# Five weight splits of the output products moved from VectorE to GpSimd

## The chip, the cores and the metric

The kernel runs on the 8 cores of one Trainium2 chip. Every core runs the same program on its own 128 of the 1024 rows (row 8t + core), and no core talks to another. A time is that of the slowest core, in device microseconds, and what is compared is the median over the timed executions.

## The reference, cut to what matters

One layer of a hybrid block, all in float32, with 1024 rows of 1024 values. Ahead of the part that is changed stand the combined projection of the normed rows, the gated linear attention (branch a) and the stick-breaking attention (branch b). The change lies in the products that follow:

```
y_a    = (rmsnorm(o_a) * silu(gate_a)) @ w_out_gla      # "og"
y_b    = (o_b * silu(gate_b)) @ w_out_sb                # "ob"
merged = sigmoid(m_a) * y_a + sigmoid(m_b) * y_b
x      = x + merged @ w_out                             # "wo"
u      = rmsnorm(x) * g_ple
x      = x + sigmoid(u @ w_ple_gate) * (p @ w_ple)      # "pg" and "ple"
return rmsnorm(x) * g_final
```

Each of the four big matrices is 1024 x 1024 float32, 4 MB.

## The kernel before, in words

TensorE multiplies rounded operands ("float32r") here, so a float32 weight W goes in as two tiles: HIGH, W rounded, and LOW = W - HIGH. A product is three passes: high x high, high x low, low x high. The weights come from HBM in 106 pieces of 512 KB (128 partitions x 1024 values), in one fixed order, into a rotating set of RAW buffers. For each piece the same steps follow:

- SP issues the load, as soon as the piece that had the buffer before has been multiplied (`load`, L530). SP issues in order.
- ACT rounds RAW into HIGH (`high_parts`, L1079, recorded at L1077). It takes the pieces in order.
- DVE subtracts: LOW = RAW - HIGH, written over RAW (`low_part`, L590, recorded at L605; L595 and L601 where a gain is multiplied in). This is the split. It counts a semaphore up, `w_low_dve`, and waits ahead of each for ACT's count `w_high`.
- PE waits for the split (`is_split`, L668) and multiplies (`half_piece`, L703, recorded at L716): six matmuls of 512 columns for a piece of ob, og and wo.

`on_pool` (L163) says which pieces GpSimd splits instead; the counts of the two engines are then apart (`w_low_pool`), and PE waits for the one that it needs. Before, that is one piece, the first of all (qa 0).

A "piece" of ob, og, wo and pg holds a quarter of the 1024 input slices for one half of the output columns; ob 0 to ob 7 are the eight pieces of w_out_sb, and so on. Between the splits DVE does the elementwise work of the products: `on` (L622, L1726: branch a's norm and gate), `onT`, `mT` and `uT` (L1452: the low parts of transposed rows, read from PSUM), `mtmp` (L1735), `mrg` (L1739 and L1742: the merge of the branches, one half of the columns at a time) and `x` (L1748). The order in which DVE does all this is written out by hand (L1711 to L1757): `low_pieces(name, i)` makes every split up to that piece that has not been made yet and is DVE's. After the merge of the first half PE transposes it (L1046), ACT makes its high part and DVE its low part, and only then is wo started; the second half follows at L1053.

GpSimd (POOL) works early, on the norm of x and the parameters, and later scales eight slices of x, `hnf` (L657); behind the eighth it has nothing to do.

Of the kernel before, what the change touches and what calls it, by code (L numbers as in the profile page):

```python
# [52 lines left out]
def hybrid_block(nc, consts, x, x_own, p_own, g_mix, w_in, wk_t, w_alpha, b_alpha, g_gla_out, w_out_gla, w_out_sb,  # L53
# [42 lines left out]
    def ends_of(name):  # L96

        return [max(i for i, (_, c) in enumerate(HALF_ORDER[name]) if c == half) for half in range(2)]
# [38 lines left out]
    name_of = {n_: k for k, n_ in piece_of.items()}  # L137
# [23 lines left out]
    RAWS, HIGHS = 5, 4  # L161

    def on_pool(n):  # L163
        return name_of[n] == ("qa", 0)

    low_no, c_ = {}, {True: 0, False: 0}
    for n_ in split_pieces:
        c_[on_pool(n_)] += 1
        low_no[n_] = c_[on_pool(n_)]
# [12 lines left out]
    def take_slots(which, few, more, once):  # L182

        slot, turn_, before_, last, count = {}, {}, {}, {}, {}
        first = dict((n, few + i) for i, (n, _) in enumerate(more))
        for i, n in enumerate(which):
            s = i if i < few else first.get(n) or min(last, key=last.get)
            slot[n], turn_[n], before_[n] = s, count.get(s, 0), last.pop(s, None)
            count[s] = count.get(s, 0) + 1
            if name_of[n] not in once:  # L190
                last[s] = n
        return slot, turn_, before_

    first_gate = piece_of["gb", 0]
    raw_slot, raw_turn, raw_before = take_slots(list(range(len(pieces))), RAWS, MORE_RAWS,
                                                (("qb", 3), ("qb", 4), ("ple", 0), ("ple", 1)))
    high_slot, _, high_before = take_slots(split_pieces, HIGHS, MORE_HIGHS, (("ple", 0), ("ple", 1)))
    RAW_FREE, HIGH_FREE = dict(MORE_RAWS), dict(MORE_HIGHS)

# [97 lines left out]
    with ExitStack() as ctx:  # L297
# [181 lines left out]
        def rms_at(row):  # L479
            return [row in rows for rows in RMS_ORDER].index(True) + 1  # L480
# [11 lines left out]
        def gain_x(eng, ins_of, b):  # L492

            eng.wait_ge(gmix_in, 16)
            eng.wait_ge(rows_sq, b + 1)
            rows = xo[:, :] if b == ROW_OWN else xin[:, b, :]
            ins_of(rows, rows, gmix[:, :], ALU.mult).then_inc(x_gain[gain_by_pool(b)], 1)
# [92 lines left out]
        def low_part(eng, ins_of, n):  # L590

            eng.wait_ge(w_high, split_no[n] + 1)
            if name_of[n][0] == "pg":
                for part, scale in slice_gains(n):
                    ins = nc.vector.scalar_tensor_tensor(  # L595
                        out=LOW[raw_slot[n]][:, part], in0=raw(n)[:, part], scalar=scale, in1=HIGH[high_slot[n]][
                            :, part].bitcast(F32), op0=ALU.mult, op1=ALU.subtract)
                ins.then_inc(w_low[False], 1)
                return
            if name_of[n][0] == "wva":  # L600
                nc.vector.scalar_tensor_tensor(  # L601
                    out=LOW[raw_slot[n]][:, :], in0=raw(n)[:, :], scalar=gain_of(n), in1=HIGH[high_slot[n]][
                        :, :].bitcast(F32), op0=ALU.mult, op1=ALU.subtract).then_inc(w_low[False], 1)
                return
            ins_of(LOW[raw_slot[n]][:, :], raw(n)[:, :], HIGH[high_slot[n]][:, :].bitcast(F32),  # L605
                   ALU.subtract).then_inc(w_low[on_pool(n)], 1)

        def low_parts(eng, ins_of, pool, done, upto):

            for n in range(done[0], upto + 1):  # L610
                if n in split_no and on_pool(n) == pool:
                    low_part(eng, ins_of, n)
            done[0] = max(done[0], upto + 1)
# [11 lines left out]
        @block.gpsimd  # L625
        def _(pool):
            g = nc.gpsimd
            done = [0]

            def low_pieces(name, i):  # L630
                low_parts(pool, g.tensor_tensor, True, done, piece_of[name, i])

            g.memset(epsc[:, :], EPS).then_inc(eps_set, 1)
            g.memset(walp_raw[:, :], 0.0).then_inc(alpha_clear, 1)
            g.memset(AT[:, :], 0.0).then_inc(at_clear, 1)
            for b in (1, 3, 5):
                gain_x(pool, g.tensor_tensor, b)
            pool.wait_ge(params_in, 112)
            g.tensor_scalar(wlr[:, :, HI, :], wlr_raw[:, :, :], 1.0, 1.0, ALU.mult, ALU.mult).then_inc(wlr_part, 1)
            pool.wait_ge(wlr_part, 1)  # L640
            g.tensor_tensor(wlr[:, :, LO, :], wlr_raw[:, :, :], wlr[:, :, HI, :].bitcast(F32), ALU.subtract
                            ).then_inc(wlr_part, 1)
            gain_x(pool, g.tensor_tensor, 6)
            gain_x(pool, g.tensor_tensor, ROW_OWN)
            low_pieces("qa", 0)
            g.tensor_scalar(walp[:, :], walp_raw[:, :], 1.0, 1.0, ALU.mult, ALU.mult).then_inc(alpha_part, 1)
            pool.wait_ge(alpha_part, 1)
            last = slice(LR_C, LR_ROWS)
            g.tensor_tensor(walp[last, :], walp_raw[last, :], walp[last, :].bitcast(F32), ALU.subtract).then_inc(
                alpha_part, 1)  # L650
            pool.wait_ge(alpha_part, 2)
            pool.wait_ge(rows_rstd, rms_at(NB - 1))
            for k in range(KD):

                pool.wait_ge(xs_in[k % 2], 16 * (k // 2 + 1))
                rs = small[:, RS:RS + NB].rearrange("p (b o) -> p b o", o=1).to_broadcast([P, NB, P])
                g.tensor_tensor(hnf[k % 2][:, :, :], hnf[k % 2][:, :, :], rs, ALU.mult).then_inc(hn_scaled, 1)  # L657

        @block.tensor
        def _(pe):  # L660
# [1141 lines left out]
def build_program(shapes):  # L1802
    nc = bass.Bass("TRN2", target_bir_lowering=False)
    args = [nc.dram_tensor(f"in_{n}", s, F32, kind="ExternalInput").ap() for n, s in shapes]
    rows = dict(shapes)["x_own"]
    out = nc.dram_tensor("out_rows", rows, F32, kind="ExternalOutput").ap()
    hybrid_block(nc, *args, out)
    return nc
# [26 lines left out]
```

## Time and profile before

| | us |
|---|---|
| median of 3 runs | 428.83 (427.54 to 428.91) |
| the profiled execution | 426.66 |
| its span on the slowest core, core 4 | 424.8 |
| spans of the eight cores | 421.2 to 424.8 |
| mean granted clock, cores 4, 5, 7 | 0.990, 0.987, 0.991 |
| mean granted clock, the other five | 0.994 to 0.995 |
| PE busy | 388.7 (92%) |
| DVE busy | 244.7 (58%) |
| ACT busy | 230.5 (54%) |
| POOL busy | 37.1 (9%), last at 317.4 |
| chain that ended last | PE 76%, DMA 9%, DVE 5%, ACT 5% |

The shares are averages over the whole span. From the start to 350 us PE is nearly always busy; from 350 us on, where ob, og, wo and pg are multiplied, it is not (7.41 of the 10 us from 350 to 360, 7.16 from 380 to 390), and DVE is (9.83 and 6.96; 10.00 from 390 to 400). The rows further below are all from the profiled execution, and from core 4 where nothing else is said.

### The profile page before, as it was taken

The numbers are of one execution on the slowest core, as the hardware profiler recorded it, in microseconds if no ns is written. First come the engines' busy times: TensorE is split into PE (matmuls) and PEld (weight loads), VectorE is DVE, ScalarE is ACT, GpSimd is POOL, SyncE is SP. The second block draws the span as 40 slices with busy tenths as digits, with TensorE's granted clock in tenths as the row PEclk, the third lists the DMA queues.
The fourth block names the chain that finished last, engine by engine and source line by source line (L and its number), as shares of the span: only waits on it lengthen the run. The fifth ranks groups of instructions, "written<-read, shape, count | busy, mean of one in ns | idle before, by whom it ended". The sixth has DMA issues, their size and how long they took to land.

```text
span 424.8 us, 6500 instructions; the slowest of 8 cores (421.2 to 424.8 us)
## 1 busy us (share of the span) xinstructions
PE 388.7 (92%) x2238; PEld 338.7 (80%) x2238; DVE 244.7 (58%) x304; ACT 230.5 (54%) x361; POOL 37.1 (9%) x25
## 2 busy tenths in 40 slices
PE   0699999999999999999999999999999997977982
PEld 0676888888889878998988988989999986755771
DVE  2488596675927613557555394412224479777984
ACT  2798747335626604578664263323135596646674
POOL 4574000000000010000001010100110000000000
PEclk9999999999999999999999999999999998999997
DMA  7992611304668960004216565740468799999801
GB/s 171 331 239 77 173 49 39 111 2 133 197 198 230 319 166 0 2 4 147 59 41 177 204 214 157 253 135 14 148 176 307 234 230 299 268 300 303 251 13 49
DMA packets 38675, 68.17 MB, mean 160 GB/s; under 512 B 5298, under 2 KB 18098, under 8 KB 38644
## 3 DMA queue, kind: packets, MB, share of 16 engines
q1 hardware_dynamic: 38356, 67.51, 54.0%
q8 instruction: 18, 0.29, 0.3%
q10 hardware_dynamic: 288, 0.26, 0.2%
q14 instruction: 13, 0.11, 0.1%
HBM read 67.24 MB, written 0.52 MB: 160 GB/s over the span
## 4 chain that ended last, share of the span: by engine, by line
PE 76%; DMA 9%; DVE 5%; ACT 5%; issue 4%; SPq 1%; ACTq 0%; DVEq 0%
PE psT L959 12%; PE psC L693 7%; PE psT L970 7%; PE psA L929 7%; PE psA L819 6%; PE psB L819 5%; PE psB L929 5%; PE psB L716 5%; PE psB L980 3%; DMA xin<-in_x 3%; PE psA L991 3%; DMA RAW<-in_w_out_gla 2%; DMA RAW<-in_w_ple_gate 2%; DVE LOW L605 2%; PE psC L891 2%
## 5 line engine op out<-in xcount | busy, mean ns | idle before, releaser
L605 DVE TENSOR_TENSOR LOW<-RAW,HIGH 128x1024 fp32r<-128x1024 f32 x73 | 87.3, 1232 | 19.8 <-ACT HIGH L1077 19.2
L1077 ACT ACTIVATE HIGH<-RAW 128x1024 fp32r<-128x1024 f32 x74 | 75.1, 1055 | 23.0 <-DMA RAW<-in_w_in 6.0
L959 PE MATMUL psT<-WT,hnh 128*128 128x512 f32 (+1 forms) x192 | 50.0, 347 | 0.0
L657 POOL TENSOR_TENSOR hnf<-hnf,small 128x1024 f32<-128x1024 f32 x8 | 15.2, 1897 | 265.2 <-DMA hnf<-in_x 265.2
L959 PEld LDWEIGHTS psT<-WT,hnh 128*128 128x128 f32 x192 | 34.0, 189 | 4.5
L959 PE MATMUL psT<-WT,hnl 128*128 128x512 f32 (+1 forms) x96 | 33.3, 347 | 0.0
L1452 DVE TENSOR_TENSOR ahl<-psT,ahh 128x512 fp32r<-128x512 f32 x8 | 5.5, 692 | 45.5 <-ACT ahh L1077 45.5
L929 PE MATMUL psA<-HT,QP 128*128 128x512 f32 (+1 forms) x144 | 29.4, 358 | 0.9 <-DVE QP L1452 0.9
L1653 DVE TENSOR_TENSOR_SCAN T<-T,T 128x1024 f32<-128x1024 f32 (+7 forms) x8 | 11.1, 1387 | 32.5 <-ACT T L1311 32.5
L693 PE MATMUL psC<-HIGH,hTo 128*128 128x512 f32 x96 | 28.8, 399 | 0.5 <-DVE LOW L605 0.5
L929 PEld LDWEIGHTS psA<-HT,QP 128*128 128x128 f32 x144 | 23.9, 189 | 5.0 <-issue 1.3
L929 PE MATMUL psB<-HT,QP 128*128 128x384 f32 (+2 forms) x144 | 25.5, 331 | 0.0
L929 PEld LDWEIGHTS psB<-HT,QP 128*128 128x128 f32 x144 | 22.9, 189 | 1.0
L819 PE MATMUL psA<-HT,HIGH 128*128 128x512 f32 x64 | 21.5, 417 | 0.0
L819 PE MATMUL psB<-HT,HIGH 128*128 128x512 f32 x64 | 21.0, 408 | 0.0
L970 PE MATMUL psT<-ATl,hnh 128*128 128x256 f32 (+2 forms) x64 | 20.3, 317 | 0.0
L970 PE MATMUL psT<-ATh,hnh 128*128 128x256 f32 (+2 forms) x64 | 20.3, 317 | 0.0
L970 PE MATMUL psT<-ATh,hnl 128*128 128x256 f32 (+2 forms) x64 | 20.2, 316 | 0.0
L693 PEld LDWEIGHTS psC<-HIGH,hTo 128*128 128x128 f32 x96 | 17.1, 188 | 3.8 <-issue 0.7
L959 PEld LDWEIGHTS psT<-WT,hnl 128*128 128x128 f32 x96 | 18.1, 188 | 2.0
L1077 ACT ACTIVATE ahh<-psT 128x512 fp32r<-128x512 f32 x8 | 4.8, 594 | 27.4 <-PE psT L970 27.4
L1681 DVE TENSOR_SCALAR wh<-psT,gain 128x512 f32<-128x512 f32 x8 | 6.0, 748 | 18.2 <-PE psT L959 18.2
(238 smaller groups left out, 883.2 us busy)
## 6 DMA issues: line engine op xcount, KB each, us to landing
RAW<-in_w_in SPq DMA_DIRECT2D x64, 512.0 KB, 6.5
xin<-in_x SPq DMA_DIRECT2D x8, 512.0 KB, 11.9
RAW<-in_wk_t SPq DMA_DIRECT2D x8, 512.0 KB, 4.9
hnf<-in_x SPq DMA_DIRECT2D x8, 512.0 KB, 6.4
RAW<-in_w_out_sb SPq DMA_DIRECT2D x8, 512.0 KB, 7.9
RAW<-in_w_out_gla SPq DMA_DIRECT2D x8, 512.0 KB, 9.6
RAW<-in_w_out SPq DMA_DIRECT2D x8, 512.0 KB, 8.3
RAW<-in_w_ple_gate SPq DMA_DIRECT2D x8, 512.0 KB, 7.9
```

The lines of the kernel that those rows point to most:

```text
L605: ins_of(LOW[raw_slot[n]][:, :], raw(n)[:, :], HIGH[high_slot[n]][:, :].bitcast(F32), ALU.subtract).then_inc(w_low[on_pool(n)], 1)
L657: g.tensor_tensor(hnf[k % 2][:, :, :], hnf[k % 2][:, :, :], rs, ALU.mult).then_inc(hn_scaled, 1)
L693: mm = t.matmul(out_, lhs[:, a, k, :], weight(n, b, o + c * BANK, BANK), start=k == 0 and (a, b) == PASSES[0], stop=k == slices - 1 and (a ...
L716: mm = t.matmul(part_of(part)[:, :], lhs[:, a, k, :], weight(n, b, j * BANK + c0 - c * BANK, width), start=k == 0 and (a, b) == PASSES[0], ...
L819: mm = t.matmul(at(("k", h))[:, half * BANK:(half + 1) * BANK], weight(n, a, k * P, P), HT[:, 4 * half:4 * half + 4, b, k, :], start=k == ...
L929: mm = t.matmul(z_of(g, max(g + 1, 2))[:, j * P:e * P], QP[:, g, a, k, :], HT[:, j:e, b, k, :], start=k == 0 and (a, b) == PASSES[0], stop ...
L959: mm = t.matmul(at((name, k))[:, (g - 4 * half) * P:BANK], h_, WT[:, g:4 * half + 4, j, b, :], start=j == 0 and (a, b) == PASSES[0], stop= ...
L970: mm = t.matmul(at(("ah", k))[:, c:w], h_, (ATl if b == LO else ATh)[:, j * w + c:(j + 1) * w], start=j == 0 and (a, b) == PASSES[0], stop ...
L980: mm = t.matmul(at("o_b")[:, h * P:(h + 1) * P], wh[k % 2][:, h, :], raw(n)[:, h * P:(h + 1) * P], start=k == 0 and h % 4 == 0, stop=k == ...
L991: mm = t.matmul(at("o_a")[:, h * DV:(h + 1) * DV], (ahl if a == LO else ahh)[k % 2][:, h, :], weight(n, b, h * DV, DV), start=k == 0 and h ...
L1077: return s.activation(out_, in_, ACT.Copy, scale=scale)
L1653: v.tensor_tensor_scan(y[:, ::-1], a[:, ::-1], y[:, ::-1], 0.0, ALU.add, ALU.add).then_inc(cum, 1)
```

## The change

GpSimd makes the splits of ob 5, og 2, og 5, wo 1 and wo 5, behind its last `hnf`. It waits, as DVE did, for ACT's count ahead of each. VectorE leaves these five out and is otherwise in the same order; ACT, PE and SP have the same instructions in the same order, and PE waits for GpSimd's count before the five products.

```diff
     def on_pool(n):
-        return name_of[n] == ("qa", 0)
+        return name_of[n] in (("qa", 0), ("ob", 5), ("og", 2), ("og", 5), ("wo", 1), ("wo", 5))
...
                 g.tensor_tensor(hnf[k % 2][:, :, :], hnf[k % 2][:, :, :], rs, ALU.mult).then_inc(hn_scaled, 1)
+            low_pieces("wo", 5)
```

On POOL the five stand at the end of its program; they are ob 5, og 2, og 5, wo 1 and wo 5 in this order:

```order
 L657 TENSOR_TENSOR hnf_157<-hnf_157,small 128x1024
 L657 TENSOR_TENSOR hnf_158<-hnf_158,small 128x1024
+L605 TENSOR_TENSOR LOW_72<-RAW_58,HIGH_81 128x1024
+L605 TENSOR_TENSOR LOW_65<-RAW_51,HIGH_85 128x1024
+L605 TENSOR_TENSOR LOW_67<-RAW_53,HIGH_80 128x1024
+L605 TENSOR_TENSOR LOW_73<-RAW_59,HIGH_83 128x1024
+L605 TENSOR_TENSOR LOW_65<-RAW_51,HIGH_79 128x1024
 L297 UNCONDITIONAL_BRANCH
```

They are added behind the last instruction that POOL had, and nothing of POOL's stands behind them.

On DVE before, from og 2 to the low part of the second half of the merge (the L605 rows are og 2, og 3, og 4; og 5, og 6; og 7, wo 0; wo 1, wo 2):

```order
L605 TENSOR_TENSOR LOW2_65<-RAW2_51,HIGH8_85 128x1024
L605 TENSOR_TENSOR LOW8_71<-RAW8_57,HIGH1_78 128x1024
L605 TENSOR_TENSOR LOW3_66<-RAW3_52,HIGH2_79 128x1024
L1739 TENSOR_TENSOR mrg_172<-psA,ma_s_166 128x512
L1742 TENSOR_TENSOR mrg_172<-mrg_172,mtmp_173 128x512
L605 TENSOR_TENSOR LOW4_67<-RAW4_53,HIGH3_80 128x1024
L605 TENSOR_TENSOR LOW0_63<-RAW0_49,HIGH4_81 128x1024
L1452 TENSOR_TENSOR mT_182<-psT1,mT_182 128x512
L605 TENSOR_TENSOR LOW7_70<-RAW7_56,HIGH5_82 128x1024
L605 TENSOR_TENSOR LOW9_72<-RAW9_58,HIGH0_77 128x1024
L1739 TENSOR_TENSOR mrg_172<-psA,ma_s_166 128x512
L1742 TENSOR_TENSOR mrg_172<-mrg_172,mtmp_173 128x512
```

The same stretch now, up to the low part of the second half:

```order
L605 TENSOR_TENSOR LOW3_66<-RAW3_52,HIGH2_79 128x1024
L1740 TENSOR_TENSOR mrg_172<-psA,ma_s_166 128x512
L1743 TENSOR_TENSOR mrg_172<-mrg_172,mtmp_173 128x512
L605 TENSOR_TENSOR LOW0_63<-RAW0_49,HIGH4_81 128x1024
L1453 TENSOR_TENSOR mT_182<-psT1,mT_182 128x512
L605 TENSOR_TENSOR LOW7_70<-RAW7_56,HIGH5_82 128x1024
L605 TENSOR_TENSOR LOW9_72<-RAW9_58,HIGH0_77 128x1024
L1740 TENSOR_TENSOR mrg_172<-psA,ma_s_166 128x512
L1743 TENSOR_TENSOR mrg_172<-mrg_172,mtmp_173 128x512
L605 TENSOR_TENSOR LOW1_64<-RAW1_50,HIGH7_84 128x1024
L1453 TENSOR_TENSOR mT_182<-psT0,mT_182 128x512
```

og 2, og 5 and wo 1 are gone from DVE; og 3, which stands ahead of the first row, and all others keep their place (the line numbers below the new line are one higher).

## Rows read from the trace of the kernel before

**Rows 1.** PE's waits, 354 to 400 us: waited for, us, times, longest.

```profile
PE psA L716 <- DVE LOW L605: 3.5, 4, 1.5
PE psC L716 <- DVE LOW L605: 2.9, 2, 1.5
PE psB L716 <- DVE LOW L605: 2.1, 1, 2.1
```

**Rows 2.** DVE's timeline from 355 us: start, us, instruction, count, idle before.

```profile
355.83 1.23 DVE L1726 TENSOR_TENSOR on<-on,ga_s 128x1024 f32<-128x1024 f32 x1 [0.17 <-DVE on L622]
356.97 5.76 DVE L605 TENSOR_TENSOR LOW<-RAW,HIGH 128x1024 fp32r<-128x1024 f32 x5
365.53 1.29 DVE L1452 TENSOR_TENSOR onT<-psT,onT 128x512 fp32r<-128x512 f32 x2 [2.80 <-ACT onT L1077]
...
369.00 1.28 DVE L1735 TENSOR_TENSOR mtmp<-psB,mb_s 128x512 f32<-128x512 f32 x2
370.20 3.49 DVE L605 TENSOR_TENSOR LOW<-RAW,HIGH 128x1024 fp32r<-128x1024 f32 x3
374.67 0.69 DVE L1739 TENSOR_TENSOR mrg<-psA,ma_s 128x512 f32<-128x512 f32 x1 [0.98 <-PE psA L716]
...
376.08 2.35 DVE L605 TENSOR_TENSOR LOW<-RAW,HIGH 128x1024 fp32r<-128x1024 f32 x2
380.31 0.69 DVE L1452 TENSOR_TENSOR mT<-psT,mT 128x512 fp32r<-128x512 f32 x1 [1.88 <-ACT mT L1077]
...
385.42 2.35 DVE L605 TENSOR_TENSOR LOW<-RAW,HIGH 128x1024 fp32r<-128x1024 f32 x2
389.66 0.69 DVE L1452 TENSOR_TENSOR mT<-psT,mT 128x512 fp32r<-128x512 f32 x1 [1.89 <-ACT mT L1077]
390.26 8.03 DVE L605 TENSOR_TENSOR LOW<-RAW,HIGH 128x1024 fp32r<-128x1024 f32 x7
```

**Rows 3.** POOL's groups: shapes, count, busy us and mean ns, idle before.

```profile
L497 POOL TENSOR_TENSOR xo<-xo,gmix 128x1024 f32<-128x1024 f32 x1 | 2.5, 2468 | 2.1 <-ACT junk L1102 2.1
L605 POOL TENSOR_TENSOR LOW<-RAW,HIGH 128x1024 fp32r<-128x1024 f32 x1 | 2.4, 2378 | 0.8 <-ACT HIGH L1077 0.8
```

**Rows 4.** DVE and POOL side by side on core 4, timelines near 246 us.

```profile
245.85 1.22 DVE L1701 TENSOR_TENSOR gb_s<-psC,gb_s 128x1024 f32<-128x1024 f32 x1
246.98 2.25 DVE L605 TENSOR_TENSOR LOW<-RAW,HIGH 128x1024 fp32r<-128x1024 f32 x1
...
246.25 1.90 POOL L657 TENSOR_TENSOR hnf<-hnf,small 128x1024 f32<-128x1024 f32 x1 [13.49 <-DMA hnf<-in_x]
```

**Rows 5.** The same stretch on core 2, DVE and then POOL.

```profile
246.62 4.05 DVE L605 TENSOR_TENSOR LOW<-RAW,HIGH 128x1024 fp32r<-128x1024 f32 x2
...
247.26 2.34 POOL L657 TENSOR_TENSOR hnf<-hnf,small 128x1024 f32<-128x1024 f32 x1 [14.49 <-DMA hnf<-in_x]
```

**Rows 6.** ACT's timeline: the roundings that the five splits and pg 2 wait for.

```profile
353.16 1.99 ACT L1077 ACTIVATE HIGH<-RAW 128x1024 fp32r<-128x1024 f32 x2
...
367.23 5.80 ACT L1077 ACTIVATE HIGH<-RAW 128x1024 fp32r<-128x1024 f32 x6
...
380.10 4.84 ACT L1077 ACTIVATE HIGH<-RAW 128x1024 fp32r<-128x1024 f32 x5
...
399.62 1.33 ACT L1077 ACTIVATE HIGH<-RAW,ple_gain 128x512 fp32r<-128x512 f32 x2
400.85 0.57 ACT L1077 ACTIVATE uT<-psT 128x512 fp32r<-128x512 f32 x1
```

**Rows 7.** The chain that ended last, in og: start, us, what.

```profile
371.56 3.02 PE psA L716 x12
...
377.44 1.63 PE psA L716 x6
```

**Rows 8.** Loads of pg's pieces: count, KB, median us from issue to landing.

```profile
RAW<-in_w_ple_gate SPq DMA_DIRECT2D x8, 512.0 KB, 7.9
```

**Rows 9.** Core 4, one stretch: length, PE, PEld, DVE, ACT, POOL busy, PEclk, DMA, GB/s.

```profile
358.60:362.00 3.40, 3.40 (x9) 2.65 (x9) 3.40 (x4) 2.12 (x2) 0.00 (x0) 0.50 0.98 333
```

## The prediction

> **What bounds the kernel now.** I read the page's slices first: up to 350 us PE never waits for long, so only the tail is in play. There I read PE's waits [rows 1]: from 354 to 400 us it stands still for 8.5 us in seven waits, and each ends with one of DVE's splits. The reader is to see that loads are not named there. DVE's timeline [rows 2] says why the splits are late: DVE has one order for everything, so og 5's split, whose weights were rounded long before, waits behind the merge of the first half, wo 1's behind the second merge, and the last seven splits run one behind the other from 390.26 to 398.29 (390.26 + 8.03). Behind them stands the sum `x`, and behind that the rest of the kernel. In such a row a split takes (8.03 - 1.22) / 6 = 1.135 us. So on paper five splits off DVE are worth up to 5.7 us.
>
> **What POOL pays and what it holds.** POOL's one split of this shape took 2.38 us, another two-operand row of POOL 2.47 [rows 3]. The question is what DVE does meanwhile. On core 4 [rows 4] POOL worked from 246.25 to 248.15. DVE's multiply of `gb_s`, which has one operand in PSUM, ran beside it in its usual 1.22. The split behind it, with RAW and HIGH both in SBUF, took 2.25 instead of 1.22 and ended at 249.23, 1.08 behind POOL's end. On core 2 [rows 5] POOL came in the middle of the first of two splits: it took 2.34 where the undisturbed one takes 1.90, so it began to work at 247.70, 0.14 before that split's end (246.62 + 1.22 = 247.84), and the two splits ended at 250.67, 1.07 behind POOL's 249.60. So the two engines take turns on something that an instruction of POOL and one of DVE with two SBUF operands both need; who waits gets the next turn; DVE instructions that read one operand from PSUM need no turn.
>
> The Trainium skill ("SBUF — State Buffer", Who interferes with whom) says that DVE with two SBUF inputs and a GpSimd instruction that reads SBUF share a read port, and that the one which has it keeps it for its whole instruction. These rows agree for the 1.90 us of `hnf`, which has one full operand; that a split with two full operands holds for all its 2.38 no row shows, and by a hold of only 1.9 the sum is the third case below.
>
> I take the whole 2.38: [rows 4] show the hold lasting as long as the instruction. The bounds are 1.9 and 2.47.
>
> **The change, step by step** (before, now; core 4).
>
> *ob 5.* ACT has rounded it at 354.21 (353.16 + 1.05) [rows 6]; POOL has it from about 354.3 to 356.7. DVE's scaling of `on` is in its way: two SBUF operands, due at 355.83, and now done at 356.7 + 1.08 = 357.78 instead of 357.06 [rows 2]. All splits of ob behind it are 0.72 later, and so is PE's longest wait, the 2.1 of [rows 1]. The split that DVE no longer makes gives nothing back: DVE waits 2.80 for `onT` there, which PE sets. Up to og 1 all is +0.72.
>
> *og 2 and og 5.* og 2 is rounded at 368.29 + 0.72 = 369.01. DVE makes og 1 until 369.08 (an instruction starts 1.22 - 1.135 = 0.08 before the one ahead of it ends, and `mtmp` starts at 369.00), now 369.80, so POOL works from 369.66 to 372.04; `mtmp` (PSUM) runs beside it. og 3 is held up: done at 372.04 + 1.08 = 373.12. og 5 is the fourth of the six roundings from 367.23, each (5.80 - 1.06) / 5 = 0.95 behind the other, so ready at 371.13 + 0.72 = 371.85; POOL gets its turn behind og 3, 373.0 to 375.4, and og 4 on DVE is done at 376.45, where it was done at 373.69 (370.20 + 3.49). That is 2.76 later. In return og 5 is ready when PE has done og 4, where before it came at 377.30 (376.08 + 1.22). Six matmuls are 3.02 - 1.63 = 1.39 [rows 7]. Before, the merge's low part `mT` came 380.31 - 377.30 = 3.01 behind og 5's split; now it comes 1.39 + 3.01 behind og 4's: 380.85, **+0.54**. The merge itself (376.5 to 377.9) and og 6 (to 379.1) are done by then.
>
> *wo 1 and wo 5.* og 7's split ends 0.60 + 1.22 behind `mT`: 382.67. wo 1, the first rounding behind `mT`, is ready at 381.15 + 0.54 = 381.69, so POOL works from 382.53 to 384.91 and wo 0 on DVE is done at 385.99, against 383.27 (380.31 + 0.60 + 1.14 + 1.22). wo 5, the fifth rounding, is ready at 384.94 + 0.54 = 385.48 and has POOL from 385.85 to 388.23. The merge's multiplication (PSUM) runs beside it; its addition, two SBUF operands, ends at about 388.8, against 385.50. PE starts a product 377.44 - 377.30 = 0.14 behind its split [rows 7] and does wo 0 and wo 1 until 385.99 + 0.14 + 2.78 = 388.9, so the merge is just in time. Before, `mT` came 389.66 - 386.64 = 3.02 behind wo 1's split; now 1.39 + 3.02 behind wo 0's: 390.40, **+0.74**.
>
> *The end.* Behind `mT` DVE has six splits instead of seven: 0.74 - 1.135 = **-0.4** at `x`. PE's last wo product is 0.74 later, and the transposes of `u` with it, to about 400.4; ACT takes them at 400.85 - 0.4, so this is hidden by a few hundredths, and uncovered it makes the sum 0 to +0.3 instead of -0.4. SP's queue: pg 2 is loaded where wo 0 lay, which PE now leaves at 387.6; with 7.9 for a load [rows 8] it is there at 395.5, and ACT wants it at 399.2 [rows 6]. pg 3 and the others stand behind it on SP and are wanted later still. ACT's order is unchanged, and POOL has nothing else to do.
>
> The sum is -0.4 on the profiled execution: 426.66 becomes 426.3. Five instructions went from an engine that needs 1.135 us for each to one that holds up the first for 2.38. With 2.47 the four turns on the path add 4 x 0.09: 0. I take -0.2, the middle. The median of the runs, 428.83, lies 2.2 above the profiled execution; the difference carries over: **428.6 us, no change that a measurement can tell** (about 0.3%, 1.3 us, is what it can).
>
> **The rivals.**
>
> *Faster: no turns.* The splits run side by side, as POOL's own early split did (its row has no sign of a wait). Then PE loses its waits before og 5 and wo 1, 1.5 each (the longest of [rows 1]), some 0.3 before og 2, and the last run on DVE is 1.135 shorter: -4.4, 424.4 us. For it: no row shows two splits meeting. Against it: [rows 4, 5] show a split and a POOL instruction in turn, on two cores.
>
> *Slower: the clock.* Behind PE's wait of 2.1 before ob 3 the granted clock of core 4 was 0.50 from 358.6 to 362.0 [rows 9], the lower of the two levels (1.2 of 2.4 GHz); what PE did before was to wait. That costs up to 3.4 / 2 = 1.7 us of matmuls. Now there is a wait before wo 0: PE ends og 7 at about 382.67 + 0.14 + 1.39 = 384.2 and gets wo 0 at 386.1, 1.9 us, longer than any behind 360 us before (1.5). If the clock falls there too, wo 0 and wo 1 are on the path to `mT` at half speed, and the sum is -0.4 + 1.7 = +1.3, or up to +1.8 with POOL at 2.47: 430.4 us. It decides from the point where the slowest core shows a second stretch at 0.50 between 384 and 390. Against it: waits of 1.5 there left the clock at 1.00 on this core.
>
> *Slightly faster: a hold of 1.9.* If POOL gives the turn back after 1.9 us, each of the four turns on the path is 0.48 shorter and the first delay 0.24 instead of 0.72. The four make -1.9 on the sum, -2.3: 426.5 us.
>
> **How the numbers follow.** Turns of the whole 2.38, clock as before: 0.60. No turns: 0.09. A short hold: 0.09. A second fall of the clock: 0.22. The likeliest case has 427.4 to 429.9 for its own range: 2.47 at the top and tighter handovers at the bottom, and runs of before lie 1.4 apart. The range of all, with the clock's 430.4 inside and the short hold's 426.5 at its edge: 426.5 to 430.8. Faster by over 0.3%: the two cases, with little from the first, 0.20. Slower: most of the clock's and some of the first, 0.24. Within: 0.56.
>
> **What will show it.** Right: POOL has five L605 rows of about 2.4 to 3.3 us (a wait included); DVE's L605 has 68 rows, and og 3, og 4 and wo 0 take 2.2 to 3.5 us where 1.22 was usual; the addition at L1743 beside wo 5 takes about 2; `mtmp` and the merge's multiplication beside POOL take their usual time; PE waits longer before ob 3 (2.8), og 4 and wo 0, and no longer before og 5 and wo 1; the seven splits at the end are six. Wrong: DVE's rows all at 1.22 (no turns; then the gain must be there), a POOL row of 1.9 between two DVE splits, or a POOL row that starts only when DVE is idle. The forecast as a whole is wrong if the slowest core differs from before by over 1.3 us with the clock as before.

## The result: slower, by the clock

The changed kernel takes 431.79 us (median of 7 runs, 430.76 to 433.44) against 428.83 (427.54 to 430.92, as many runs), a ratio of 1.0067 (1.0041 to 1.0094): slower by 3.0 us, outside the predicted range. In its profiled execution, 431.16 us, the cores span 423.1 to 429.6, and the mean granted clock is 0.983 to 0.991, where it was 0.987 to 0.995.

The page after: busy time, the row of the granted clock in 40 slices, and the two groups of splits (columns as before).

```profile
PE 391.3 (91%) x2238; PEld 341.1 (79%) x2238; DVE 249.1 (58%) x299; ACT 230.3 (54%) x361; POOL 52.2 (12%) x30
...
PEclk9999999999999999999999999999999997998997
...
L605 DVE TENSOR_TENSOR LOW<-RAW,HIGH 128x1024 fp32r<-128x1024 f32 x68 | 87.7, 1323 | 19.5 <-ACT HIGH L1078 18.8
...
L605 POOL TENSOR_TENSOR LOW<-RAW,HIGH 128x1024 fp32r<-128x1024 f32 x6 | 16.4, 2743 | 60.1 <-ACT HIGH L1078 60.1
```

DVE makes 68 splits and POOL five more, as meant. But DVE is not less busy, 249.1 us where it was 244.7: its splits now take 1.32 on the mean, waits for a turn included. And the row of the clock has dips near 360 and 390 us, of the 40 slices' 34th and 37th.

DVE's and then POOL's timeline after, core 4, to be read against [rows 2].

```profile
357.39 2.74 DVE L1727 TENSOR_TENSOR on<-on,ga_s 128x1024 f32<-128x1024 f32 x1 [0.17 <-DVE on L622]
...
373.04 1.28 DVE L1736 TENSOR_TENSOR mtmp<-psB,mb_s 128x512 f32<-128x512 f32 x2
374.24 5.60 DVE L605 TENSOR_TENSOR LOW<-RAW,HIGH 128x1024 fp32r<-128x1024 f32 x2
...
384.23 0.69 DVE L1453 TENSOR_TENSOR mT<-psT,mT 128x512 fp32r<-128x512 f32 x1 [1.86 <-ACT mT L1078]
384.84 4.55 DVE L605 TENSOR_TENSOR LOW<-RAW,HIGH 128x1024 fp32r<-128x1024 f32 x2
...
390.10 2.08 DVE L1743 TENSOR_TENSOR mrg<-mrg,mtmp 128x512 f32<-128x512 f32 x1
...
395.46 0.69 DVE L1453 TENSOR_TENSOR mT<-psT,mT 128x512 fp32r<-128x512 f32 x1 [2.15 <-ACT mT L1078]
396.07 6.89 DVE L605 TENSOR_TENSOR LOW<-RAW,HIGH 128x1024 fp32r<-128x1024 f32 x6
...
356.69 2.37 POOL L605 TENSOR_TENSOR LOW<-RAW,HIGH 128x1024 fp32r<-128x1024 f32 x1 [37.95 <-ACT HIGH L1078]
372.47 6.28 POOL L605 TENSOR_TENSOR LOW<-RAW,HIGH 128x1024 fp32r<-128x1024 f32 x2 [13.42 <-ACT HIGH L1078]
385.56 2.75 POOL L605 TENSOR_TENSOR LOW<-RAW,HIGH 128x1024 fp32r<-128x1024 f32 x1 [6.80 <-ACT HIGH L1078]
389.00 2.62 POOL L605 TENSOR_TENSOR LOW<-RAW,HIGH 128x1024 fp32r<-128x1024 f32 x1 [0.69 <-ACT HIGH L1078]
```

These are the forecast turns: og 3 and og 4 take 5.60 together, wo 0 ends at 389.39 (384.84 + 4.55), 1.08 behind POOL's 388.31, and the run at the end has six splits. `mtmp`, with an operand in PSUM, keeps its time.

PE after, core 4: its waits from 354 to 400 us as in [rows 1], then the product of wo 0 with the idle time before it, then two stretches of the clock as in [rows 9].

```profile
PE psB L717 <- DVE LOW L605: 3.6, 1, 3.6
PE psC L717 <- DVE LOW L605: 3.2, 2, 1.8
PE psA L717 <- DVE LOW L605: 3.1, 3, 1.5
...
389.64 0.47 PE L717 MATMUL psC<-HIGH,mT 128*128 128x512 f32 x1 [1.81 <-DVE LOW L605]
...
360.05:366.88 6.83, 5.46 (x13) 4.38 (x14) 4.63 (x5) 2.12 (x2) 0.00 (x0) 0.50 0.87 292
390.77:394.18 3.41, 3.41 (x11) 2.51 (x10) 2.54 (x2) 0.00 (x0) 0.85 (x1) 0.50 0.76 235
```

Here is the loss. PE's wait before ob 3 is 3.6 instead of 2.1, and from 360.05, while PE still waits (to 361.42), the clock is at its lower level for 6.8 us; PE's wait before wo 0 is new, 1.81, and behind it comes a second stretch at 0.50. A stretch at 0.50 is called a fall from here on. All eight cores have a fall in ob (three before), seven have one in wo (none before). A fall is 3.4 us long, but on cores 0 and 4, the two slowest, the one in ob has 6.8.

To compare cores I cut the end of the kernel at DVE's rows: from the start of `obT`'s low part to the end of `on` (S1), then to the starts of `onT`'s low part (S2), of the first `mT` (S3), of the second (S4) and of `x` (S5). They agree between cores to some hundredths, so what a fall costs is read off. In us, "/" parts cores without and with a fall (the kernels below the second row are those of the experiments):

| kernel | S1 | S2 | S3 | S4 | S5 |
|---|---|---|---|---|---|
| before | 9.13 | 6.94 / 8.49 | 14.77 | 9.34 | 8.55 |
| after | 9.90 (10.3 to 10.7 on cores 0, 2, 4) | - / 8.28 to 9.43 | 14.65 | 9.69 / 11.23 | 7.42 |
| memset, no reads | 9.13 | 6.95 / 8.49 | 12.4 | 7.63 | 7.42 |
| after, waits filled | 9.90 (10.5, 11.3 on two) | 6.9 | 14.65 | 9.7 (9.8 on three) | 7.42 |
| og 5, wo 1 first | 9.13 | 6.9 / 8.49 | 12.98 | 7.6 | 8.55 |
| reads alone | 9.5 to 10.4 | 6.9 / 8.48 | 16.72 | 11.35 | 8.55 |
| late wo 0, wait 1.68 | 9.13 | 6.94 / 8.49 | 14.75 | 9.55 | 8.55 |
| late wo 0, wait 1.88 | 9.13 | 6.94 / 8.50 | 14.77 | 9.75 / 11.29 | 8.55 |

In two groups of the runs below the granted clock was at 0.81, not 0.50, for stretches of up to 54 us on every kernel profiled: where the kernel before took 440.72 us no time is used, only stages of single cores, and where it took 430.02 (7 to 15 us at 0.81 from about 345) the times are read as ratios.

Without falls the five stages differ by +0.77 - 0.04 - 0.12 + 0.35 - 1.13 = -0.2 (S2 from the filled kernel). A fall of 3.4 us costs 1.55 (1.34 on core 1, where it began in the wait), the 6.8 us of cores 0 and 4 cost 2.5.

### The profile page after: what moved, and what is told of

It reads as the page before. It is cut to its first block, busy times and chain, and to the rows that moved or that the text cites. A ratio compares the mean times of both kernels' runs of the same rounds, so it can differ in the third digit from the quotient of the medians.

```text
span 429.6 us, 6500 instructions; the slowest of 8 cores (423.1 to 429.6 us)
## 1 busy us (share of the span) xinstructions
PE 391.3 (91%) x2238; PEld 341.1 (79%) x2238; DVE 249.1 (58%) x299; ACT 230.3 (54%) x361; POOL 52.2 (12%) x30
## 4 chain that ended last, share of the span: by engine, by line
PE 78%; DVE 5%; DMA 5%; SPq 5%; issue 3%; ACT 2%; POOL 1%; DVEq 0%; ACTq 0%; POOLq 0%
PE psT L960 12%; PE psT L971 7%; PE psC L694 7%; PE psA L930 7%; PE psB L717 6%; PE psA L820 5%; PE psB L820 5%; PE psB L930 5%; PE psB L981 3%; SPq L525 3%; PE psC L717 3%; DVE LOW L605 3%; PE psA L992 3%; DMA RAW<-in_w_out_sb 3%; PE psC L892 2%
## 5 line engine op out<-in xcount | busy, mean ns | idle before, releaser
L605 DVE TENSOR_TENSOR LOW<-RAW,HIGH 128x1024 fp32r<-128x1024 f32 x68 | 87.7, 1323 | 19.5 <-ACT HIGH L1078 18.8
L657 POOL TENSOR_TENSOR hnf<-hnf,small 128x1024 f32<-128x1024 f32 x8 | 16.2, 2022 | 265.2 <-DMA hnf<-in_x 265.2
L605 POOL TENSOR_TENSOR LOW<-RAW,HIGH 128x1024 fp32r<-128x1024 f32 x6 | 16.4, 2743 | 60.1 <-ACT HIGH L1078 60.1
```

## Experiments

Theory A: the turns give back what DVE sheds, and the falls behind PE's longer waits make the loss. Theory B: the turns make it. Theory C, later: the falls need GpSimd's work, not the wait. Ratios are to the kernel before, run on the same chip beside each kernel; what 1 us is in them is 0.0023. Not all the kernels ran on one chip.

**Without reads.** For the five pieces of GpSimd:

```diff
+            if on_pool(n) and name_of[n][0] != "qa":
+                nc.gpsimd.memset(LOW[raw_slot[n]][:, :].bitcast(F32), 0.0).then_inc(w_low[True], 1)
                 return
             ins_of(LOW[raw_slot[n]][:, :], raw(n)[:, :], HIGH[high_slot[n]][:, :].bitcast(F32),
```

> The changed kernel, but GpSimd writes the five low parts with one memset each instead of a subtraction: it reads nothing from SBUF and VectorE still sheds the five splits (the low parts of these five pieces are left out). Theory A (the turns give back what VectorE sheds, and the +3 us come from the falls of the granted clock behind PE's longer waits): without turns VectorE's splits behind ob 2 keep 1.2 us, the stage to on is 9.1 again instead of 9.9, the waits before og 4 and wo 0 go, and the time is 4.4 below the kernel before: 424.4 us (424 to 425.3), with no fall between 380 and 395. Theory B (handing work to GpSimd late costs by itself, by the order of PE and of the loads, whatever GpSimd does): as the changed kernel, 431 to 432 us.

422.58 us where the kernel before has 427.86, 0.9879 (0.9837 to 0.9921): the time is below my range of 424 to 425.3, which I had counted from 428.83. DVE and POOL on core 0:

```profile
370.76 2.35 DVE L608 TENSOR_TENSOR LOW<-RAW,HIGH 128x1024 fp32r<-128x1024 f32 x2
...
371.81 0.95 POOL L606 MEMSET LOW<- 128x1024 f32 x1 [1.89 <-ACT HIGH L1081]
```

A memset in the middle of two splits leaves them at 2.35. S3 and S4 are 2.3 and 2.1 shorter than in the changed kernel without falls: that is what the turns cost it. Five falls in ob as with the old wait of 2.1, none in wo.

**Idle products in the waits.** They write to a PSUM bank that is free there. The second kernel is the kernel before, with 7 ahead of ob 3 and 5 each ahead of og 5, og 7, wo 1 and wo 3.

```diff
+                for _ in range(times):
+                    t.matmul(at(name)[:, 0:BANK], obT[:, HI, 0, :], obT[:, HI, 0:4, :], start=True, stop=True)
...
+                keep_busy(("onT", 0), {3: 11}.get(i, 0))
                 half_piece("ob", i, obT)
...
+                keep_busy(("mT", 1), {4: 5, 7: 5}.get(i, 0))
                 half_piece("og", i, onT)
...
+                keep_busy(("mT", 0), {0: 6, 3: 5}.get(i, 0))
                 half_piece("wo", i, mT)
```

> The changed kernel, with idle products on PE (nobody reads them) in its five longest waits: 11 before ob 3, 5 each before og 4, og 7 and wo 3, 6 before wo 0, at 0.23 us each. VectorE, GpSimd and all turns stay as they are. Theory A (the clock makes the +3): no fall between 355 and 395 on any core, the stage to onT 7 us instead of 8.5 and that to the second mT 9.7 instead of 11.2, time 428.7 us (428 to 429.5), 3 below the changed kernel. Theory B (the turns make it, the clock only follows): VectorE's row is what is waited for, so the time stays at 431 to 432 us with the clock at 1.0 throughout.

> The kernel before, with idle products on PE in its waits: 7 before ob 3, 5 each before og 5, og 7, wo 1 and wo 3. Theory A: on the kernel before three of the eight cores had one fall of the clock, worth 1.5 us each, the slowest core among them; without it 427.3 us (427 to 428), a gain of 0.8 to 1.8. Theory B: 428.8, no change.

427.48 us, 0.9978 (0.9949 to 1.0006), and 426.53, 0.9964 (0.9939 to 0.9988): no core of either has a fall between 355 and 395. Core 4 of the first, columns as in [rows 9]:

```profile
355.00:395.00 40.00, 36.30 (x161) 28.08 (x160) 34.87 (x30) 24.44 (x28) 14.10 (x5) 1.00 0.94 295
```

Both times are half a us below my ranges, and the kernel before is 1.0 lower here as well. So of the 0.0067 the falls are 0.0067 + 0.0022 = 0.0089 (3.8 us) in the changed kernel, less the 0.0036 (1.5 us) that the kernel before pays for its own. The remaining 0.0014 (0.6 us) has an interval of about 0.004 and is no measured difference.

On two cores of the filled kernel S1 was longer still. Core 4: ScalarE's roundings (the first row waits for ob's load, the second begins with ob 5), POOL, and the scaling of `on`.

```profile
353.40 1.07 ACT L1085 ACTIVATE HIGH<-RAW 128x1024 fp32r<-128x1024 f32 x1 [2.13 <-DMA RAW<-in_w_out_sb]
355.27 2.00 ACT L1085 ACTIVATE HIGH<-RAW 128x1024 fp32r<-128x1024 f32 x2
...
356.46 2.42 POOL L605 TENSOR_TENSOR LOW<-RAW,HIGH 128x1024 fp32r<-128x1024 f32 x1 [38.29 <-ACT HIGH L1085]
...
356.60 3.36 DVE L1734 TENSOR_TENSOR on<-on,ga_s 128x1024 f32<-128x1024 f32 x1 [0.17 <-DVE on L622]
```

Where the loads of ob run late, POOL takes its turn 0.14 ahead of `on`, which then pays 2.1 instead of the usual 0.8.

**One operand, and four or one of the five.** The first kernel reads RAW alone; the others have a shorter list.

```diff
+            if on_pool(n) and name_of[n][0] != "qa":
+                nc.gpsimd.tensor_scalar(LOW[raw_slot[n]][:, :], raw(n)[:, :], 0.0, 1.0, ALU.mult, ALU.mult).then_inc(w_low[True], 1)
...
-        return name_of[n] in (("qa", 0), ("ob", 5), ("og", 2), ("og", 5), ("wo", 1), ("wo", 5))
+        return name_of[n] in (("qa", 0), ("og", 2), ("og", 5), ("wo", 1), ("wo", 5))
...
+        return name_of[n] in (("qa", 0), ("ob", 5))
```

> The changed kernel, but GpSimd writes the five low parts by an instruction that reads one operand from SBUF instead of two (RAW times 0; the low parts of these five pieces are left out). Theory A1 (any GpSimd instruction that reads SBUF makes VectorE's two-operand instructions take turns, for as long as it lasts): an instruction of some 1.2 us holds half as long as the subtraction's 2.4, so of the 5.2 us between the kernels with and without reads about half is left: 425 to 426.5 us, and VectorE's splits before og 4 and wo 0 take 1.7 to 2.3. Theory A2 (only GpSimd instructions with two operands take turns): as with the memsets, 422.6 us, all splits at 1.2.

424.10 us, 0.9899 (0.9844 to 0.9954). On core 0:

```profile
370.94 1.05 POOL L606 TENSOR_SCALAR LOW<-RAW 128x1024 fp32r<-128x1024 f32 x1 [1.29 <-ACT HIGH L1081]
...
369.85 3.21 DVE L608 TENSOR_TENSOR LOW<-RAW,HIGH 128x1024 fp32r<-128x1024 f32 x2
```

The pair ends at 373.06, 1.07 behind POOL's 371.99, the same handover. So A1 in the mechanism; it lasts only 1.05, most of it beside DVE's waits (S3 12.35, S4 8.30), and the time came out 0.9 below my lower end. On core 5 PE once waited 1.87 in wo, and a fall of 3.4 us began behind it.

> The changed kernel without ob 5 on GpSimd: og 2, og 5, wo 1 and wo 5 alone. Theory A: the stage to on is 9.1 as before, PE waits 2.1 before ob 3, and the clock falls there on some of the cores alone; the turns of og and wo stay (stages of 14.7, 9.7 and 7.4 without falls, 1.5 more for a fall behind the wait before wo 0). By these the part up to the result is 71.0 without falls and 72.5 with the one in wo, against 71.6 and 73.1 of the kernel before: 427.5 to 430 us, about as the kernel before. Theory B (each turn adds to the time, four fifths of the +3 are left): 431.2 us whatever the clock does.

> The kernel before with ob 5 alone on GpSimd. Theory A: the stage to on is 9.9 instead of 9.1, PE's wait before ob 3 grows from 2.1 to 2.9, and with it the fall of the clock in ob comes on all eight cores instead of some (to onT 8.3 to 8.5 us); og and wo as before, with waits of 1.5 and no fall. So 0.8 above the slowest cores of the kernel before, 428.7 us where that has 427.9, at most 430. Theory B (the turn alone): the 0.8 as well, but the granted clock in ob as on the kernel before, on three or so of the cores.

429.54 us, 1.0032 (1.0005 to 1.0058): six cores with a fall in ob, six in wo, and not the same six. And 429.59, 1.0031 (0.9993 to 1.0070): S1 9.90, and PE's wait of 2.9 brings a fall in ob on five cores, not on all eight as I expected. The first loses a little; for the second the interval allows no change. A's stages hold: without ob 5 S3 to S5 are those of the changed kernel, and S1 is 9.13.

**The price of the turns by themselves.** The kernel before, with five unneeded subtractions on POOL, which PE waits for ahead of pg 0.

```diff
+            for j, (name, i) in enumerate((("ob", 5), ("og", 2), ("og", 5), ("wo", 1), ("wo", 5))):
+                pool.wait_ge(w_low[True], 1 + j)
+                pool.wait_ge(w_high, split_no[piece_of[name, i]] + 1)
+                g.tensor_tensor(gp[:, :], ggla[:, :], ggla[:, :], ALU.subtract).then_inc(w_low[True], 1)
...
+                    pe.wait_ge(w_low[True], 6)
```

> The kernel before with all its splits on VectorE, and besides five subtractions on GpSimd that nobody needs (two operands from SBUF, at the times at which the changed kernel has its five). It tells the price of the turns by themselves. Theory A: each holds VectorE by up to 2.2 us: the stage to on 9.9, that to the first mT 14.8 + 3 to 3.5, that to the second mT 9.3 + 2 to 3, and falls of the clock behind the longer waits: 433 to 437 us. Theory B (a hold costs only what the changed kernel is slower by): 429 to 431.

435.04 us where the kernel before has 430.02, 1.0096 (1.0061 to 1.0130): S3 and S4 longer by 2.0 each. B falls: five turns cost 4 to 5 us, and DVE's five splits are worth about as much (5.2 without reads). These subtractions read one tile twice and last 1.90 where they wait for nothing; the real splits last 2.38, so their turns cost no less. But PE waited 1.95 before wo 1 here, and no core had a fall behind it, though theory A expected one. Product and clock on core 0:

```profile
396.79 0.47 PE L721 MATMUL psC<-HIGH,mT 128*128 128x512 f32 x1 [1.95 <-DVE LOW L605]
...
392.00:400.00 8.00, 4.85 (x22) 3.62 (x22) 6.02 (x6) 1.97 (x3) 1.90 (x1) 1.00 0.85 205
```

So I asked whether the wait makes the fall.

**Which wait brings the fall.** VectorE makes unneeded subtractions ahead of wo 0's split; GpSimd has no late work.

```diff
+                if c == 1:
+                    low_pieces("og", 7)
+                    v.tensor_tensor(gp[:, :], ggla[:, :], ggla[:, :], ALU.subtract)
+                    v.tensor_tensor(res[:, 0:832], ggla[:, 0:832], ggla[:, 0:832], ALU.subtract)
-                low_pieces(*(("og", 4), ("wo", 0))[c])
+                low_pieces(*(("og", 4), ("wo", 1))[c])
```

First came this kernel without the line `low_pieces("og", 7)`, two kernels with one wait filled alone, and one with POOL's unneeded subtractions at wo 1 and wo 5 alone.

> The kernel before, GpSimd without late work; VectorE makes two subtractions that nobody needs (2.05 us together) ahead of wo 0's split, and wo 1's split stands ahead of the second merge. PE's waits are then nearly those of the changed kernel: 1.5 before og 5, 1.4 before og 7, 1.8 before wo 0, none before wo 1. Without a fall the stage to the second mT is 9.4 us as in the kernel before. Theory A (the wait brings the fall): a fall between 383 and 392 on most cores, that stage 10.9 on them, and the time 1 to 1.5 above the kernel before. Theory C (it needs GpSimd's work): no fall there on any core, and the time of the kernel before within 0.4.

The work stood ahead of og 7's split instead (that line was missing), so PE waited 3.4 there: of cores 2 and 3 one had a fall behind it (S4 11.25), one none (9.71). Inconclusive.

> The changed kernel with six idle products on PE in its wait before wo 0 alone. Theory A: no fall in wo, the stage to the second mT 9.7 on all cores, the falls in ob stay on nearly all: 1.5 below the changed kernel, 430.2 us where the kernel before has 428.8 (about 1.003 of it). Theory C: the falls in wo stay, 1.0067.

> The changed kernel with eleven idle products on PE in its wait before ob 3 alone. Theory A: no fall in ob, the stage to onT 6.9 on all cores; the falls in wo stay on most: 1.5 to 2.5 below the changed kernel, 0.999 to 1.003 of the kernel before. A rival: the fall is only put off and comes behind og 7 or wo 0 on all eight cores, with another stretch of it in og: 1.0067.

With wo 0's wait filled, S4 was 9.67 to 9.74 on all eight cores, and falls of 3.4 us behind ob 3's wait stayed on four; with ob 3's filled, falls in wo stayed on four (S4 11.2 to 11.3).

> The kernel before with all its splits on VectorE, and two subtractions on GpSimd that nobody needs, at the times of wo 1 and wo 5 alone. PE's waits become 1.3 before wo 0 and 1.95 before wo 1, the stage to the second mT 11.35 without a fall, ob and og as in the kernel before: 2.0 above it, 1.0047 of it. Theory A: the longer waits bring a fall there on most cores, 12.9 for that stage, 1.008. If there is none again, a wait of 1.95 alone doesn't bring the fall.

Behind the wait of 1.96 before wo 1 the clock fell on cores 0, 1 and 3 and not on core 2. The same wait, then, with and without a fall. Two more kernels, on another chip:

> The kernel before, GpSimd without late work; VectorE makes two subtractions that nobody needs (2.05 us together) between og 7's split and wo 0's, and wo 1's split stands ahead of the second merge. PE waits 1.8 before wo 0 and not before wo 1, as in the changed kernel; without a fall the stage to the second mT is 9.3 to 9.6 us. Theory A (the wait brings the fall): a fall behind that wait on most cores, the stage 10.9 to 11.1 on them, 1.0 to 1.5 above the kernel before. Theory C (it needs GpSimd's work): no fall there on any core, the time of the kernel before within 0.4.

> The changed kernel with idle products in two waits alone, eleven before ob 3 and six before wo 0; its waits of 1.4 before og 4, og 7 and wo 3 stay empty. Theory A (those two waits bring the falls): no fall between 355 and 395, stages of 6.9 to onT and 9.7 to the second mT, and the ratio that all fillers together gave, 0.998 (0.995 to 1.001). If the falls only move on to the waits of 1.4: 1.002 to 1.007.

The second: 429.14 us, 0.9993 (0.9960 to 1.0026), no fall on any core between 355 and 395. So these two waits carry the loss, to within the interval; those of 1.4 bring no fall. The first: 428.75 us, 0.9995 (0.9963 to 1.0026), no fall behind wo 0, but the wait was 1.68, not 1.81. So 0.2 us more of the same work:

> As the run with VectorE's extra work ahead of wo 0's split, with that work 0.2 longer: PE waits 1.38 before og 7 and about 1.88 before wo 0, where the changed kernel has 1.38 and 1.81, and GpSimd has no late work. Without a fall the stage to the second mT is 9.7 us. Theory A (the wait brings the fall): a fall between 384 and 395 on most cores, 11.2 for that stage, 1 to 1.5 above the kernel before. Theory C (it needs GpSimd's work beside it): no fall there on any core, the time of the kernel before within 0.6.

429.84 us, 1.0047 (1.0020 to 1.0073). Product and clock, of the shorter wait (core 1 of the run before) and of the longer (core 0 of this one):

```profile
384.49 0.47 PE L716 MATMUL psC<-HIGH,mT 128*128 128x512 f32 x1 [1.68 <-DVE LOW L605]
...
382.80:392.00 9.20, 6.36 (x29) 4.80 (x29) 8.24 (x10) 4.98 (x7) 0.00 (x0) 1.00 0.90 250
```

```profile
381.94 0.52 PE L716 MATMUL psC<-HIGH,mT 128*128 128x512 f32 x1 [1.89 <-DVE LOW L605]
...
382.20:385.60 3.40, 3.40 (x9) 2.64 (x9) 3.05 (x4) 0.00 (x0) 0.00 (x0) 0.50 0.61 188
```

Five of eight cores fell, at 1.55 each. Theory C falls: a wait made by DVE alone does it. What decides on one core, and why GpSimd's subtractions alone made 1.95 without a fall, stays open. The kernels with 1.68 and with 1.88 ran on different chips, so a share of the chip in that difference is not excluded.

**Better orders.** The waits before og 5 and wo 1 can go without a second engine: the first kernel moves these splits ahead of the merges, the second also og 7 and wo 3 ahead of `mT`, the third and fourth also (fourth: with og 5 and wo 1 alone) `on` behind ob 5's split.

```diff
-                low_pieces(*(("og", 4), ("wo", 0))[c])
+                low_pieces(*(("og", 5), ("wo", 1))[c])
...
-                low_pieces(*(("og", 6), ("wo", 2))[c])
+                low_pieces(*(("og", 7), ("wo", 3))[c])
...
-            low_pieces("ob", 2)
+            low_pieces("ob", 5)
```

> The kernel before, with og 5's split ahead of VectorE's first merge instead of behind it, and wo 1's ahead of the second: the same engine, no turns. Both theories say that PE's waits of 1.5 before og 5 and wo 1 go, while each merge comes 1.14 later and its transposes wait: PE reaches the transposes 1.5 earlier and waits for the merge, so each half gains 1.5 less what the later merge takes, 0.4 to 1.5: 426 to 428 us, a gain of 1 to 3. A rival: the merge is the longest way to mT, and the move costs 1.14 for each half: 431 us.

> The kernel with og 5 and wo 1 ahead of the merges on VectorE (424.3 us), and besides og 7 and wo 3 ahead of mT's low parts instead of behind them: VectorE stands idle there for 1.1 and 1.0, while it waits for ScalarE's rounding of mT. Expected: PE's waits of 1.35 before og 7 and 1.2 before wo 3 go, the second mT is up to 1.3 earlier, and the run of splits at the end is six instead of seven, 1.13 shorter: 421.5 to 423 us. A rival: mT is held up by the splits by as much, and nothing is gained: 424.3.

> The kernel with og 5, og 7, wo 1 and wo 3 moved ahead (424.0 us), and besides VectorE's scaling of on, 3.1 us in all, behind the splits of ob 3 to ob 5 instead of ahead of them. By the clock: PE's wait of 2.1 before ob 3 goes, and with it every fall of the clock in ob; onT's transposes wait for on alone and come up to 2 us earlier. By the loads: DMA is busy without a gap from 345 to 395 us in that kernel, and the last weights (pg) come too late on some cores already, so what PE gains before them is waited for again: 423 to 424. With room in the loads 421.5 to 422.5.

> The kernel with og 5 and wo 1 alone ahead of the merges (424.3 us), and besides the scaling of on behind the split of ob 5. By the clock and the chain: no wait before ob 3, no fall in ob, onT earlier by up to 2, so 422 to 423. By the loads: what is gained in ob is waited for at the last weights, 423.5 to 424.3.

In turn 424.26 us, 0.9905 (0.9876 to 0.9935); 423.95, 0.9892 (0.9859 to 0.9925); 427.20 where before has 430.02, 0.9918 (0.9888 to 0.9947); 425.89, 0.9883 (0.9854 to 0.9912). By the ratios all beat the kernel before by 3.5 to 5 us, and so the changed one, but not each other. The second missed its 421.5 to 423 and came out near its rival's 424.3; the third and fourth took longer than expected, the third by its ratio too, so what moving `on` gains is not shown. The first gains 1.8 in S3 and 1.7 in S4, more than my 0.4 to 1.5: DVE had stood idle for 0.98 ahead of the merge [rows 2], so the split that moved there took little from it. The second has shorter stages still (S4 6.54, S5 7.41) and waits later, here on core 4:

```profile
393.31 2.59 ACT L1077 ACTIVATE HIGH<-RAW,ple_gain 128x512 fp32r<-128x512 f32 x4 [2.60 <-DMA RAW<-in_w_ple_gate]
```

On this core, the slowest, pg's loads are what is waited for next. The fourth takes S1 and S2 together from 16.07 to 14.8 to 15.0 on seven cores, with no wait before ob 3, so no fall there can hang on it.

## Why the prediction was wrong

- *Turns of the whole 2.38*: right. POOL's rows are 2.4 to 3.4, DVE's held rows of 1024 columns end 1.07 to 1.08 behind them, PSUM operands need no turn. The Trainium skill ("SBUF — State Buffer", Who interferes with whom) adds that a GpSimd instruction which only writes does not contend; the memset beside two splits of the usual 2.35 agrees.
- *ob 5, +0.72*: +0.77 on five cores; mis-sized on cores 0, 2 and 4, 1.2 to 1.5, where ob's loads were late. I had taken ScalarE's time from one core of one execution.
- *og and wo, -0.18 and +0.20 on the stages*: -0.12 and +0.35. *The end, -1.135*: -1.13. The waits before og 5 and wo 1 went. The sum, -0.4, was -0.2 up to `x`, and 0.15 more behind it.
- *The clock as before, 0.60*: the step that failed. The falls are worth 0.0053 of the 0.0067 (2.3 us) by the filled kernels. I priced a fall rightly (1.7 against 1.55) and named its place, the wait before wo 0, but gave it 0.22, because waits of 1.5 had left the clock alone; 1.8 did not, on seven of eight cores. And I had PE's wait before ob 3 grow from 2.1 to 2.8 without a price, with a fall behind the 2.1 in my own rows [rows 9]. So even the rival's sum is too low: on core 4 the five stages together grew by 3.1, where it has 1.3. Of the 1.8 between, 0.96 is the fall in ob, now 6.8 us long, and 0.8 the later `on`.
- *No turns, -4.4*: it was not so; without reads the kernel before is undercut by 5.2.

## What to carry to other kernels

Work on operands in SBUF that is given to GpSimd while VectorE subtracts out of SBUF was paid for in turns here; first ask whether the late instruction can stand earlier on its own engine, which here was worth some 4 us (0.9905). And a wait of PE that grows has two prices, its length and the clock behind it: look for stretches at 0.50 behind the present waits, and count every wait that becomes as long.

## What I had not expected of the hardware

- Where the longest wait in og and wo was 1.35 to 1.7, no core had a fall of this kind behind it (six kernels, 48 cores; on two of them another stretch, 30 us long and at 0.81, began at 389 and left S4 as it was). With 1.8 to 1.9 before wo 0, 18 of 24 had one (three kernels), and with 2.1 before ob 3, 35 of 64 (eight kernels), with 2.9 to 3.6 there 13 of 16 (two). Against the order stand the eight cores with 1.95 before wo 1 and no fall.
- One operand read by GpSimd is enough for a turn: 1.05 us of it, and the split behind ended 1.07 later.
